# Gate and up products in seven half-depth parts, with other work moved between engines and stages

## What was changed

With gate as the left and up as the right part of the weights (rows of the product), the depth of 1024 split in two halves, and the 1024 tokens of a half split in two columns of 512, a group is a 2 by 2 block product. It is computed with seven products of half depth (4 matmuls each, 28 in all) in place of eight. DVE makes sums and differences of the weight blocks (into VW, now of three slots, and in place in the slot) two groups ahead, and of the token blocks once per half (into BX, and in place in XT). ScalarE copies partial results out of PSUM and applies silu; DVE combines them; GpSimd takes the last subtraction and both products into ACT_. The first halves' token sums and first two weight sums are made in the last tiles of the output projection, those of later slabs within the down stages. Normalisation that waited in gate and up (gamma, beta, and the casts) moves into the first down stage of each half; the last tile's moves behind the first mixer block of the next layer. In the mixers the pooling add, the second pooling and the value normalisation take another order.

```diff
-                for c in range(2):
...
-                    for r, (key, signal, done) in enumerate((("ga", m_ga, a_g), ("up", m_up, v_act))):
-                        o = bank((key, 2 * g + c), done, 2 * g + c + 1)
-                        for k in range(8):
-                            i = e.matmul(o[:], lhsT=w[:, r, k, :], rhs=XT[:, k, col:col + 512], start=(k == 0), stop=(k == 7))
-                        i.then_inc(signal, 1)
+                e.wait_ge(v_wsum, g + 1)
+                if m == 0:
+                    e.wait_ge(v_bsum, 2 * (2 * l + h) + 2)
+                def product(o, lhs, rhs, first, signal):
+                    for k in range(4):
+                        r = e.matmul(o[:], lhsT=lhs[:, k, :], rhs=rhs(k), start=(first and k == 0), stop=(k == 3), skip_group_check=not first)
+                    r.then_inc(signal, 1)
+                ou = bank(("fu", g), v_t22, g + 1)
+                product(ou, s[:, 1], lambda k: XT[:, k, c0:c0 + 512], True, m_fu)
+                ov = bank(("fv", g), a_fw, g + 1)
+                product(ov, s[:, 2], lambda k: XT[:, 4 + k, c0 + 512:c0 + 1024], True, m_fv)
+                ox = bank(("fx", g), a_g1, g + 1)
+                product(ox, w[:, 3], lambda k: XT[:, 4 + k, c0:c0 + 512], True, m_fx)
+                oy = bank(("fy", g), v_c12, g + 1)
+                product(oy, w[:, 0], lambda k: XT[:, k, c0 + 512:c0 + 1024], True, m_fy)
+                e.wait_ge(a_fv, g + 1)
+                product(ov, s[:, 0], lambda k: BX[:, 0, k, :], False, m_fv2)
+                e.wait_ge(v_c21, g + 1)
+                product(ox, w[:, 1], lambda k: BX[:, 2, k, :], False, m_fx2)
+                e.wait_ge(a_fu, g + 1)
+                product(ou, w[:, 2], lambda k: BX[:, 1, k, :], False, m_fu2)
...
# ScalarE, per group (was: two silu of 512 columns out of PSUM)
+                            copy_u(g)
+                            copy_v(g)
+                            if m > m0:
+                                silu_2(g - 1)
+                            copy_w(g)
+                            silu_1(g)
...
# DVE, token sums (once per half, in two parts c)
+                e.scalar_tensor_tensor(out=BX[:, 0, :, cols], in0=n1[:, 0], scalar=-1.0, in1=n2[:, 1], op0=ALU.mult, op1=ALU.subtract).then_inc(v_bread, 1)
+                e.tensor_tensor(out=BX[:, 1:3, :, cols], in0=n1, in1=n2, op=ALU.add).then_inc(v_bread, 1)
...
+                e.tensor_tensor(out=bass.AP(XT, at + 512, b12_b21), in0=bass.AP(XT, at + 512, b12_b21), in1=bass.AP(XT, 4 * SEQ + at + 512, b22_b11),
+                                op=ALU.subtract).then_inc(v_bsum, 1)
# DVE, weight sums (per group: 1024 + 512 + 1024 bf16 columns)
+                e.tensor_tensor(out=s[:, 0:2, :], in0=bass.AP(w, 0, [[2048, 128], [1024, 2], [1, 512]]), in1=b[:, 3, :].unsqueeze(1).to_broadcast([128, 2, 512]), op=ALU.add).then_inc(v_wread, 1)
+                e.tensor_tensor(out=s[:, 2, :], in0=b[:, 0, :], in1=b[:, 1, :], op=ALU.add).then_inc(v_wread, 1)
...
+                e.tensor_tensor(out=bass.AP(w, 512, [[2048, 128], [512, 2], [1, 512]]), in0=bass.AP(w, 512, [[2048, 128], [-512, 2], [1, 512]]),
+                                in1=bass.AP(w, 1536, [[2048, 128], [-512, 2], [1, 512]]), op=ALU.subtract).then_inc(v_wsum, 1)
# DVE, combinations (each 512 fp32 columns, one operand in PSUM)
+                e.tensor_tensor(out=FU[g % 2], in0=PS[where[("fx", g)]][:], in1=FU[g % 2], op=ALU.add).then_inc(v_c21, 1)
+                e.tensor_tensor(out=FV[g % 2], in0=PS[where[("fy", g)]][:], in1=FV[g % 2], op=ALU.add).then_inc(v_c12, 1)
+                e.tensor_tensor(out=PS[where[("fx", g)]][:], in0=PS[where[("fx", g)]][:], in1=FW[g % 2], op=ALU.subtract).then_inc(v_c11, 1)
+                e.tensor_tensor(out=FW[g % 2], in0=FW[g % 2], in1=PS[where[("fu", g)]][:], op=ALU.add).then_inc(v_t22, 1)
# DVE, order in gate and up
-                            gated(l, h, m, 0)
-                            late_norm(l, h, m)
-                            gated(l, h, m, 1)
+                            sum_21(g)
+                            sum_12(g)
+                            if m + 2 < m0 + nm:
+                                weight_sums_1(l, h, m + 2)
+                                weight_sums_2(l, h, m + 2)
+                            sum_11(g)
+                            part_22(g)
# DVE, output projection, tile i
+                    if i in (11, 12):
+                        weight_sums_1(l, 0, i - 11)
+                        weight_sums_2(l, 0, i - 11)
+                    if i in (13, 14):
+                        token_sums(l, 0, i - 13)
# DVE, down, first slab of a half, tile i
+                                gamma(l, h, i + (0 if h else 8))
+                                residual(dtile(l, h, 0, i, 0), t, 0, ALPHA, None)
+                                beta(l, h, i + (0 if h else 8))
+                                residual(dtile(l, h, 0, i, 1), t, 1, ALPHA, None)
# DVE, down, second slab of the first half
+                                if h == 0 and i in (3, 4):
+                                    token_sums(l, 1, i - 3)
# GpSimd, per group
+                e.tensor_tensor(out=FW[g % 2], in0=FV[g % 2], in1=FW[g % 2], op=ALU.subtract).then_inc(g_c22, 1)
...
+                e.tensor_tensor(out=ACT_[:, ml, 0:512], in0=FG[g % 2], in1=FU[g % 2], op=ALU.mult).then_inc(g_o1, 1)
...
+                e.tensor_tensor(out=ACT_[:, ml, 512:1024], in0=FV[g % 2], in1=FW[g % 2], op=ALU.mult).then_inc(g_o2, 1)
# mixers, DVE
-                        if n == 0 and l > 0 and t < 2:
-                            if t == 0:
-                                variance(l - 1, 1, 15)
-                                gamma(l - 1, 1, 15)
-                            beta(l - 1, 1, 14 + t)
...
                     pooling(l, n, 0)
                     value_norm(l, 4 * n + 2)
-                    value_norm(l, 4 * n + 3)
-                    conv_z(l, n, 0)
                     pooling(l, n, 1)
+                    value_norm(l, 4 * n + 3)
+                    conv_z(l, n, 0)
+                    if n == 0 and l > 0:
+                        variance(l - 1, 1, 15)
...
+                    if n == 0 and l > 0:
+                        beta(l - 1, 1, 14)
+                        gamma(l - 1, 1, 15)
+                        beta(l - 1, 1, 15)
# mixers, GpSimd
                         value_sub(l, 4 * n + t)
+                        if t >= 2:
+                            pool_add(l, n, t - 2)
                         value_rstd(l, 4 * n + t)
```

More of the change, by code:

```diff
@@ L200, in used_up @@
             if p < 12:
-                return m_up, 2 * group(l, h, p) + 2
+                return m_fu2, group(l, h, p) + 1
             if p < 18:
@@ L204, in used_up @@
             if p < 28:
-                return m_up, 2 * group(l, h, p - 6) + 2
+                return m_fu2, group(l, h, p - 6) + 1
             return m_out, dtile(l, h, 1, 7, 1) + 1
@@ L332, in products @@
                     return r
-                e.wait_ge(v_act, 2 * group(l, h, m0 + nk - 2) + 2)
+                e.wait_ge(g_o2, group(l, h, m0 + nk - 2) + 1)
                 first = [bank(("o", dtile(l, h, s, 0, nh)), v_res, dtile(l, h, s, 0, nh) + 1) for nh in range(2)]
@@ L337, in down @@
                     products(first[nh], 0, nh, range(nk - 1))
-                e.wait_ge(v_act, 2 * group(l, h, m0 + nk - 1) + 2)
+                e.wait_ge(g_o1, group(l, h, m0 + nk - 1) + 1)
+                e.wait_ge(g_o2, group(l, h, m0 + nk - 1) + 1)
                 for nh in range(2):
@@ L440, in cast, with copy_u, copy_v, copy_w @@
                 e.activation(out=XB[k % 2][:], in_=X[:, i, :], func=AF.Copy).then_inc(a_cast, 1)
[L442 to L446, removed]
+            def copy_u(g):
+                e.wait_ge(m_fu, g + 1)
+                if g >= 2:
+                    e.wait_ge(g_o1, g - 2 + 1)
+                e.activation(out=FU[g % 2], in_=PS[where[("fu", g)]][:], func=AF.Copy).then_inc(a_fu, 1)
+            def copy_v(g):
+                e.wait_ge(m_fv, g + 1)
+                if g >= 2:
+                    e.wait_ge(g_o2, g - 2 + 1)
+                e.activation(out=FV[g % 2], in_=PS[where[("fv", g)]][:], func=AF.Copy).then_inc(a_fv, 1)
+            def copy_w(g):
+                e.wait_ge(m_fv2, g + 1)
+                e.activation(out=FW[g % 2], in_=PS[where[("fv", g)]][:], func=AF.Copy).then_inc(a_fw, 1)
+            def silu_1(g):
+                e.wait_ge(v_c11, g + 1)
+                e.activation(out=FG[g % 2], in_=PS[where[("fx", g)]][:], func=AF.Silu).then_inc(a_g1, 1)
+            def silu_2(g):
+                e.wait_ge(g_c22, g + 1)
+                e.activation(out=FV[g % 2], in_=FV[g % 2], func=AF.Silu).then_inc(a_g2, 1)
             for q in range(4):
@@ L470, in scalar_program @@
                         gate_gelu(l, n, j)
+                    if n == 0 and l > 0:
+                        for i in range(13, NT):
+                            cast(l - 1, 1, i)
```

(71 more changed lines are left out.)

66 lines of the change are left out of this document (38 added, 28 removed).

## The program it belongs to

```python
def swiglu(h, w_gate_up, w_down):
    gu = h @ w_gate_up
    g, u = gu[..., :D_FF], gu[..., D_FF:]
    return (jax.nn.silu(g) * u) @ w_down

for l in range(DEPTH):
    proj = x @ w_in[l]
    ...                                   # three mixers: short conv, pooling, chunked gating
    mix = jnp.concatenate([ya, yb, yc], axis=-1) @ w_o[l]
    h = layer_norm(ALPHA * x + mix, ln1_g[l], ln1_b[l])
    x = layer_norm(ALPHA * h + swiglu(h, w_gate_up[l], w_down[l]), ln2_g[l], ln2_b[l])
```

## Baseline

| | us |
|---|---|
| time, median of 3 runs | 2745.08 (lowest 2742.28) |
| the profiled execution's own time | 2740.11 |
| its span | 2738.6 |
| TensorE busy in the span | 2586.8 (94%), granted clock 0.98 |
| DVE busy | 1279.1 (47%) |
| ScalarE busy | 689.4 (25%) |
| GpSimd busy | 487.2 (18%) |
| gate and up, share of the chain that ended last | 44% |
| down, share of that chain | 22% |
| TensorE idle at L271 (pooling's product) for DVE L531 and L535 | 33.9 + 31.3 |

### Its profile

One profiled execution on the slowest core, in us unless ns is written; L12 is line 12 of the kernel. 1 busy time (PEld: TensorE's weight loads), 2 busy tenths in 40 slices (PEclk: granted clock), 3 DMA queues, 4 the chain that ended last, 5 costly groups with the idle time before them and its releaser, 6 DMA issues.

```text
span 2738.6 us, 36715 instructions; the slowest of 8 cores (2730.1 to 2738.6 us)
## 1 busy us (share of the span) xinstructions
PE 2586.8 (94%) x12320; PEld 1179.9 (43%) x12320; DVE 1279.1 (47%) x2313; ACT 689.4 (25%) x1080; POOL 487.2 (18%) x832
## 2 busy tenths in 40 slices
PE   3789999999989999999989999999998999999998
PEld 1344444444434444444434444444443444444443
DVE  2558332332577733232277763233337784323325
ACT  1334202211333420220233341122024343022112
POOL 3232101100144200010134210010014421011000
PEclk8899999999999999999999999999999999999999
DMA  9005639557432384796950356749364049484462
GB/s 222 1 1 81 102 55 142 75 83 95 79 58 41 63 119 78 88 98 53 124 99 9 55 88 95 83 74 125 61 106 85 1 79 97 52 143 81 104 108 70
DMA packets 177671, 224.21 MB, mean 82 GB/s; under 512 B 128080, under 2 KB 130896, under 8 KB 177488
## 3 DMA queue, kind: packets, MB, share of 16 engines
q0 software_dynamic: 46784, 164.78, 39.8%
q1 hardware_dynamic: 130704, 57.08, 14.2%
HBM read 348.83 MB, written 8.39 MB: 130 GB/s over the span
## 4 chain that ended last, share of the span: by engine, by line
PE 85%; DVE 5%; issue 4%; POOL 2%; DMA 1%; ACT 1%; SPq 1%; DVEq 0%; POOLq 0%; ACTq 0%
PE P L320 44%; PE P L331 22%; PE P L262 8%; PE P L299 8%; DVE SM L496 1%; DVE TR L528 1%; POOL TR L787 1%; DMA PSC<-pool_scaleT 1%; DVE TR L531 1%; DMA W<-w_dn_t 1%; PE P L252 1%; PE P L282 1%; DVE SM L499 1%; SPq L861 0%; PE P L271 0%
## 5 line engine op out<-in xcount | busy, mean ns | idle before, releaser
L320 PE MATMUL P<-XT,W 128*128 128x512 bf16 x5632 | 1218.2, 379 | 0.0
L320 PEld LDWEIGHTS P<-XT,W 128*128 128x128 bf16 x5632 | 551.2, 98 | 664.3
L331 PE MATMUL P<-W,BIG 128*128 128x512 bf16 x2816 | 612.6, 380 | 4.7 <-DMA W<-w_dn_t 4.7
L585 DVE SCALAR_TENSOR_TENSOR X<-X,P 128x512 f32<-128x512 f32 x384 | 259.4, 686 | 396.2 <-PE P L331 358.0
L262 PE MATMUL P<-XT,W 128*128 128x512 bf16 x1792 | 423.5, 394 | 0.0
L331 PEld LDWEIGHTS P<-W,BIG 128*128 128x128 bf16 x2816 | 275.9, 98 | 339.0 <-issue 8.2
L618 DVE TENSOR_TENSOR BIG<-P,ER 128x512 bf16<-128x512 f32 x176 | 121.6, 692 | 409.8 <-PE P L320 380.2
L446 ACT ACTIVATE VR<-P 128x512 f32<-128x512 f32 x176 | 105.0, 597 | 806.1 <-PE P L320 806.1
L618 DVE TENSOR_TENSOR BIG<-P,VR 128x512 bf16<-128x512 f32 x176 | 121.7, 692 | 394.9 <-PE P L320 388.2
L262 PEld LDWEIGHTS P<-XT,W 128*128 128x128 bf16 x1792 | 178.1, 101 | 215.3 <-issue 31.3
L733 POOL DMA_DIRECT2D W<-w_gu_t x176 | 93.7, 543 | 782.3 <-PE P L320 398.6
(11 more groups left out here) (60 smaller groups left out, 1089.0 us busy)
## 6 DMA issues: line engine op xcount, KB each, us to landing
W<-w_gu_t POOLq DMA_DIRECT2D x176, 512.0 KB, 12.3
W<-w_dn_t POOLq DMA_DIRECT2D x88, 512.0 KB, 9.4
W<-w_chunks POOLq DMA_DIRECT2D x28, 512.0 KB, 12.7
X<-x SPq DMA_DIRECT2D x16, 512.0 KB, 14.4
W<-w_o_t POOLq DMA_DIRECT2D x16, 512.0 KB, 7.3
out<-X SPq DMA_DIRECT2D x16, 512.0 KB, 2.8
GBUF<-ln_g SPq DMA_DIRECT2D x8, 512.0 KB, 11.4
BBUF<-ln_b SPq DMA_DIRECT2D x8, 512.0 KB, 13.6
```

Of the source, the lines that this page charges most:

```text
L320: i = e.matmul(o[:], lhsT=w[:, r, k, :], rhs=XT[:, k, col:col + 512], start=(k == 0), stop=(k == 7))
L331: r = e.matmul(o[:], lhsT=ACT_[:, k, i * 128:(i + 1) * 128], rhs=ws[k // 2][:, k % 2, nh * 512:(nh + 1) * 512], start=(k == 0), stop=(k == ...
L585: e.scalar_tensor_tensor(out=xs, in0=xs, scalar=alpha, in1=PS[where[("o", k)]][:], op0=ALU.mult, op1=ALU.add, accum_out=None if kn is None ...
```

## On the chip

New time over old: 0.9932, so faster.

| | before | after |
|---|---|---|
| time, median (us) | 2745.08 | 2720.12 |
| ratio to before, 95% interval | | 0.9932 [0.9905, 0.9960] |
| the profiled execution: own time, span | 2740.11, 2738.6 | 2721.72, 2720.2 |
| four mixer stages | 668.4 | 631.8 |
| four output projections | 221.1 | 239.0 |

The kernel is 0.7% faster, about 19 us, where 145 were forecast. The medians in this document are over all executions, some of which are slow ones in which half of the chip shows a lower granted clock; the ratios compare the fast executions alone, and so the two medians above lie further apart (25 us) than the ratio says. The last four rows are from the traces of the slowest core: each stage runs from its first product on TensorE to the first one of the next stage, the last down stage to the end.

What follows compares the result with a forecast made beforehand. Where the change acts, TensorE was taken to bound the kernel: 2745 - 152 (fewer products) + 8 (DVE) + 4 (slab ends) + 15 (sums ahead of first groups) - 20 (mixers) = 2600 us, range 2560 to 2670.

Steps and rivals of the forecast that it cites:

- Gate and up are bound by TensorE, and four products less in each of 176 groups are worth 152 us: Gate and up: 28 products of 0.216 us make 6.06 us a group, 152 us less if other engines keep up.
- DVE keeps up; 8 us allowed for it: Gate and up: DVE needs about 4.5 us a group at double rate, at most 6.1; 8 us allowed.
- The strongest way to the other side: GpSimd and DVE slow each other: GpSimd operations 2.1 us, its group 6.9, kernel 2760 us; within 2% had 0.10.
- GpSimd needs 1.06 us for 512 columns: Gate and up: three GpSimd operations of 1.06 us each plus a 0.54 us load issue, 3.7 us a group.
- Slab ends, 4 us: At slab ends the mixer's chain, about 4.2 us, is as long as the 18 or 22 covering products; 4 us added.
- Token and weight sums ahead of the first group, 15 us: Output stage: added DVE sums make TensorE wait 1 to 9 us before each layer's first group, four times; 15 us.
- Mixers, 20 us back: Mixers' first block loses late normalisation and casts, pooling goes forward; of 20.3 us idle in each of three layers, 20 back in all.

## Looking back

### Why the prediction was wrong

The forecast was 2600 us, 145 less than before; it came to 2720. Its parts, one by one:

- *Gate and up are bound by TensorE, and four products less in each of 176 groups are worth 152 us.* The arithmetic holds: with most of GpSimd's or of DVE's added work cut a group takes 6.04 us, as forecast (6.06). But in the changed kernel gate and up went from 1220 to 1204 us only.
- *DVE keeps up; 8 us allowed for it.* **This step failed.** It added durations of operations as each takes alone, 4.5 to 6.1 us a group, and alone they came out well: weight sums of 1024, 512 and 1024 columns take 0.68, 0.42 and 0.69 us, so the double rate that was taken as the better case is real. Beside GpSimd two of them take 1.57 and 1.48 us (medians), 1.95 us more in a steady group, and the sum had nothing for that. **The main cause of the small gain is that DVE's sums with two SBUF operands and GpSimd's elementwise operations shut each other out.** With GpSimd's three operations cut to 16 columns and nothing else changed, the kernel took 2615 us in place of 2720; with DVE's sums cut instead, 2628. In the first of these gate and up took 1115 us in place of 1204.
- The same step left out who waits for whom. The longer sums delay silu on ScalarE, which stood ahead of the next group's copies out of PSUM, and DVE's next sums wait for those copies. This round takes 6.87 us where TensorE needs 6.05. With silu put behind the copies and all work kept, a group took 6.52 us and the kernel 2671. Without contention the same round would be 6.86 - 0.89 - 1.07 = 4.9 us, by the spacing of starts in the trace, and not felt: that is why contention is the main cause and ScalarE's order the second, which makes it dearer.
- *The strongest way to the other side*, DVE and GpSimd slowing each other, a group of 6.9 us and 2760 us, was the right mechanism, but stood outside the sum: a time within 2% of before, as 2760 and 2720 both are, was given 0.10. It was laid on GpSimd, at 2.1 us for each of its three operations. Two of them stayed at 1.26 us in the median and the last went to 1.71; it was DVE, with ScalarE, that closed the round, so that the nearly right group (6.87 us) was luck. The Trainium skill ("SBUF — State Buffer", section "Who interferes with whom") says that a DVE instruction with two SBUF inputs contends with a GpSimd instruction that reads SBUF, and that the later one fully blocks until the first is done. This case's traces agree: 512 columns took 1480 to 1501 ns in all 117 overlaps and 410 to 422 ns in the 59 others, and a sum with one operand in PSUM took 692 ns either way.
- *GpSimd needs 1.06 us for 512 columns.* It took 1.26 us with no sum of DVE beside it, 19% more, and that did not matter for the pace of the groups: with DVE's sums cut and GpSimd's work whole a group took 6.04 us.
- *Slab ends, 4 us.* They cost more: TensorE waited 15.8 us there for GpSimd's last product, and the down stages grew by 16 us. With GpSimd's work cut they stood at 619 us again, as before.
- *Token and weight sums ahead of the first group, 15 us.* TensorE waited 17.3 us for them in four waits, and the output projections grew by 18: the wait was sized well. What it left out is the clock: at these waits it fell to 1.2 GHz, for about 20 us of gate and up in all, which is about 10 us lost (an estimate: half of that time).
- *Mixers, 20 us back.* They gave 37 us between the traces, and their new order alone on the kernel before took 2702 us, a ratio of 0.984 (31 us less in the mixers, 38 in the whole span). The 20 us were meant for the three later layers, and there the traces give 20 (6.0, 8.1 and 5.8); the other 17 are from the first layer (221.5 to 204.9 us), for which the prediction had nothing. The match in the later layers is in part luck: in the second layer the first block's wait for pooling fell from 10.3 to 5.4 us as thought, but six waits of 1.3 to 2.1 us in the later blocks also went, and one of 5.9 us came in their place.
- Not seen at all: *weights are wanted two groups ahead of their use*, while the slots that they load into come free with the end of the down stage. DVE waited 31.6 us for them, TensorE up to 3.9 us at once, and there too the clock fell to 1.2 GHz: with the token sums' waits gate and up have 40 us at that clock, about half of it from the weights, where the kernel before had 2. Moving these sums into the slab's second group, on top of GpSimd's work cut, took the kernel from 2615 to 2596 us, and gate and up from 1115 to 1093.

With contention and the weights' wait taken away (and with them most of the gated product) the kernel thus takes 2596 us, close to the forecast sum; the sum described a kernel in which the engines do not meet. That closeness is in part luck as well: the first layer's mixers gave 17 us that were not in the sum, and gate and up, at 1093 us, are still 24 us above the 1068 that the products less would make. Not tried: the whole computation without contention, and what of the output projection's 18 us could be saved.

### What to carry to other kernels

Before elementwise work is put on GpSimd beside DVE, ask of each DVE operation that can fall beside it how many of its operands are in SBUF: as in these traces, with two, count the durations of both engines one after the other, not side by side; with one in PSUM, side by side is right. When work is moved so that one engine's result feeds another's, add up the round from a sum to the same sum of the next group over all engines in their program order, and compare that, not busy time, with the bottleneck's group. When an operation is made earlier than its use, its inputs are wanted earlier too: check the load that is issued last.

### What the runs showed of the hardware

- The shut-out shows as duration, not as idle time. DVE was 76% busy in the changed kernel; the record of the blocked operation begins while GpSimd's still runs (306.88 us, where GpSimd's ends at 308.08), and only its spread (410 / 1484 / 1501 ns, min / median / max) gives it away.
- It goes both ways, and the blocked one ends only behind the end of the other (the DVE sum 0.28 us behind it in the median): GpSimd's product took 1.71 us behind a DVE sum and 1.26 without; a GpSimd copy with one operand took 1.13 in place of 0.61 us, and made the DVE sum behind it 0.83 in place of 0.42.
- In the changed kernel's gate and up the clock was at 1.2 GHz in nine stretches, each with a wait of TensorE of 2.6 to 4.4 us at it; its 99 waits of 0.6 to 0.8 us show none.
- The granted clock is not only full or half: once a group of seven products takes 6.04 or 6.52 us, intervals at 0.81 to 0.82, from 4 to 15 us long, appear inside gate and up. With GpSimd cut they are 11, 58 us in all, none with a wait of TensorE over 0.3 us in it or in the 10 us ahead; with silu behind the copies they are 77 us. The kernel before and the changed kernel have none, and the mixers' part alone has 16 us, all in the mixers. A product takes 0.26 us there in place of 0.216. No run here shows what brings them on.
